# Retention block: the values of heads 1 to 3 as seven block products, made directly behind the key pair

### What does this kernel compute?

```python
def retention_mixer(h, w_in, out_g, w_out):
    proj = h @ w_in
    q = rotary(...); k = rotary(...)      # 256 columns per head
    v = proj[..., 2*dq:2*dq+dv]           # 512 columns per head
    g = proj[..., 2*dq+dv:]
    # scores with decay, times v: ret
    ret = rms_norm(ret, out_g)
    y = ret * silu(g)
    return y @ w_out
```

### What was edited?

For heads 1 to 3 the values (1024 inputs x 512 columns for 512 tokens) become one more 2 x 2 block product with seven products, each of 2 token blocks x 4 input blocks x 3 matmuls of 256 columns; head 0 stays plain. Weight forms are 1024 columns wide, so each takes two cells. The stage moves: the next head's values come directly behind the key pair, and the output features of this head behind them. GpSimd makes seven low parts of 1024 columns in place of four, VectorE four sums of 1024 columns and six additions in PSUM, ScalarE seven high parts in place of four and six copies. The rotation of the next head's queries and keys on VectorE is split in steps between them; the query pair's copy p5 goes ahead of the row split; and at the end of the block the additions to the row sum of the next norm come one place later.

```diff
+            if h in V_PAIRED:
+                half, odd = ((1, 0), (1, 1), (0, 0), (0, 1))[v]
+                u["rv", h, v] = [("b_w_in", 0, k, 2048 + 512 * h + 256 * half, 256) for k in range(odd, 8, 2)]
+            else:
+                u["bv", h, v] = [("b_w_in", 0, k, 2048 + 512 * h, 512) for k in (2 * v, 2 * v + 1)]
...
+    if key[0] == "rv":
+        return [[("w_lo", (key[0:2], "s3"))], [("w_lo", (key[0:2], "a22"))], [("w_lo", (key[0:2], "a11")), ("r_sum", (key[0:2], "s3"))],
+                [("w_lo", (key[0:2], "a12")), ("r_sum", (key[0:2], "s4"))]][second]
...
+V_ORDER = ("s1", "a11", "s2", "s4", "s3", "a22", "a12")
...
+def v_sum(P, h, name):
+
+    return {"s1": P.m["SQ"][:, 0:NXW], "s2": P.m["TMP"][:, 0:NXW], "s3": v_raw(P, h, "a21"), "s4": P.m["SQ"][:, 0:NXW]}[name]
...
+def pe_value_pair(P, e, h):
+
+    pair = ("rv", h)
+    for z in range(4):
+        listed(P, ("rv", h, z))
+    o = [bank(P, e, (("bv", h), j), True) for j in range(4)]
+    for name in V_ORDER:
+        cells(P, (pair, name), 2)
+
+    def product(name, b, out, first, ready=None):
+        key = (pair, name)
+        hi, lo = P.cell(key, NXW)
+        if ready:
+            e.wait_ge(*P.at(*ready))
+        if b == 0:
+            e.wait_ge(*P.at("w_lo", key))
+        for q in range(4):
+            if name in ("a11", "a12", "s4"):
+                k, c = 2 * q + (name != "a11"), slice(256 * (name == "s4") + 128 * b, 256 * (name == "s4") + 128 * b + 128)
+                rh, rl = P.H(k, 0)[:, c], P.H(k, 1)[:, c]
+            else:
+                form, c = {"s1": "t1", "s2": "t2", "s3": "t3", "a22": "t4"}[name], slice(128 * b, 128 * b + 128)
+                rh, rl = r_tx(P, q, 0, form)[:, c], r_tx(P, q, 1, form)[:, c]
+            w = slice(256 * q, 256 * q + 256)
+            e.matmul(out, rh, hi[:, w], start=first and q == 0, stop=False, skip_group_check=True)
+            e.matmul(out, rh, lo[:, w], start=False, stop=False, skip_group_check=True)
+            t = e.matmul(out, rl, hi[:, w], start=False, stop=q == 3, skip_group_check=True)
+        t.then_inc(*P.sig("prod", (pair, name, b)))
+        P.end["cell", key] = ("prod", (pair, name, 1))
+    chain, left, right = [o[b][:, 256:512] for b in range(2)], [o[b][:, 0:256] for b in range(2)], [o[b + 2][:, 0:256] for b in range(2)]
+    for b in range(2):
+        product("s1", b, right[b], True)
+    for b in range(2):
+        product("a11", b, chain[b], True)
+    for b in range(2):
+        product("s2", b, chain[b], False, ("ct", (pair, "p1", b)))
+    for b in range(2):
+        product("s4", b, right[b], False, ("ct", (pair, "p5", b)))
+    for b in range(2):
+        product("s3", b, chain[b], False, ("ct", (pair, "u2", b)))
+    for b in range(2):
+        product("a22", b, chain[b], False, ("c22", (pair, b)))
+        product("a12", b, left[b], False)
+    for j in range(4):
+        drop(P, (("bv", h), j))
...
 def pe_ret(P, e):
...
+        if h == 0:
+            for _ in tokens(P, e, ("bv", h), [("bv", h, u) for u in range(4)]):
+                pass
...
         drop(P, (name, "row"))
+        if h < 3:
+            pe_value_pair(P, e, h + 1)
...
             part(q, "p1")
+            part(q, "p5")
         act_row_split(P, e, name, 3, 2.0)
         if h < 3:
-            part(q, "p5")
             forms(q, "a22")
             part(q, "u2")
-            forms(k, "a11", "s1")
+            forms(k, "a11", "s1", "s2")
             act_row(P, e, name, False)
-            forms(k, "s2", "a12")
+            forms(k, "a12", "s3")
             part(k, "p1")
             y_high(h, 0)
-            forms(k, "s3")
             part(k, "p5")
+            forms(k, "s4")
             y_high(h, 1)
-            forms(k, "s4")
             part(k, "u2")
+            forms(k, "a22")
             y_high(h, 2)
-            forms(k, "a22")
+            value_forms(h + 1, "s1")
             y_high(h, 3)
-            hi_to(P, e, P.ahead(("bout", h, 0)))
+            value_forms(h + 1, "a11", "s2")
+            value_part(h + 1, "p5")
+            value_forms(h + 1, "s4")
+            value_part(h + 1, "p1")
+            value_forms(h + 1, "s3")
+            value_part(h + 1, "u2")
+            value_forms(h + 1, "a22")
             qk_split(h + 1, 0)
+            value_forms(h + 1, "a12")
+            value(h + 1, 2)
+            hi_to(P, e, P.index.get(("bout", h, 0), 0) + 1)
+            value(h + 1, 3)
+            value(h + 1, 0)
             qk_split(h + 1, 1)
+            value(h + 1, 1)
...
+    def value_sum(h, name):
+        key, dst = (("rv", h), name), v_sum(P, h, name)
+        a11, a12, a21, a22 = (v_raw(P, h, raw) for raw in ("a11", "a12", "a21", "a22"))
+        if name == "s1":
+            e.wait_ge(*P.at(*v_raw_in(P, h, "a21")))
+            e.wait_ge(*P.at(*v_raw_in(P, h, "a22")))
+            t = e.tensor_tensor(dst, a21, a22, ALU.add)
+        elif name == "s2":
+            e.wait_ge(*P.at(*v_raw_in(P, h, "a11")))
+            e.wait_ge(*P.at("r_sum", (("rv", h), "s1")))
+            e.wait_ge(*P.at("y_lo", (h - 1, 3)))
+            t = e.tensor_tensor(dst, v_sum(P, h, "s1"), a11, ALU.subtract)
+        elif name == "s3":
+            t = e.tensor_tensor(dst, a11, a21, ALU.subtract)
         else:
...
+            e.wait_ge(*P.at(*v_raw_in(P, h, "a12")))
+            e.wait_ge(*P.at("r_sum", (("rv", h), "s2")))
+            e.wait_ge(*P.at("w_lo", (("rv", h), "s1")))
+            t = e.tensor_tensor(dst, a12, v_sum(P, h, "s2"), ALU.subtract)
+        t.then_inc(*P.sig("r_sum", key))
...
+            if h < 3 and i == 0:
+                value_sum(h + 1, "s1")
             if h == 3 and i in (1, 3):
                 add(2, *((2, 1) if i == 1 else (3, 0)))
             if i:
                 y_low(i - 1)
         P.end["ps", (name, "row")] = ("y_norm", (h, 3))
+        if h < 3:
+            right(k)
         y_low(3)
         if h == 3:
             add(2, 3, 1)
         if h < 3:
-            right(k)
-            turned(h + 1, 0)
+            turned(h + 1, 0, "first")
+            value_sum(h + 1, "s2")
             upper(k)
-            turned(h + 1, 1)
+            value_sum(h + 1, "s4")
+            value_sum(h + 1, "s3")
+            turned(h + 1, 0, "second")
+            value_c(h + 1, "c12", 0)
+            value_c(h + 1, "c12", 1)
+            turned(h + 1, 0, "low")
+            value_c(h + 1, "c22", 0)
+            value_c(h + 1, "c22", 1)
+            turned(h + 1, 1, "first")
+            value_low(h + 1, 2)
+            value_low(h + 1, 3)
+            value_c(h + 1, "c11", 0)
+            turned(h + 1, 1, "second")
+            value_c(h + 1, "c11", 1)
+            value_low(h + 1, 0)
+            turned(h + 1, 1, "low")
+            value_low(h + 1, 1)
+            e.wait_ge(*P.at("w_lo", (("rv", h + 1), "s4")))
         for mp in range(1 if h == 2 else 4):
+            if h < 3 and mp == (0 if h == 2 else 2):
+                sums(("bg", 2 * h + 2), "s1")
+            if h < 2 and mp == 3:
+                sums(("bg", 2 * h + 2), "s2")
             for z in range(2):
                 m = 2 * mp + z
                 add(h, mp, z)
                 if h == 3 and m:
-                    dve_x(P, e, after, m - 1)
-    dve_x(P, e, after, 7)
+                    dve_x_lo(P, e, after, m - 1)
+                    if 1 < m < 7:
+                        dve_acc(P, e, after, m - 1)
+        if h == 2:
+            sums(("bg", 2 * h + 2), "s2")
+    dve_x_lo(P, e, after, 7)
+    dve_acc(P, e, after, 6)
+    dve_acc(P, e, after, 7)
...
+            for name in V_ORDER:
+                key = (("rv", h + 1), name)
+                hi, lo = P.cell(key, NXW)
+                e.wait_ge(*P.at("w_hi", key))
+                e.tensor_tensor(lo, v_raw(P, h + 1, name) if name[0] == "a" else v_sum(P, h + 1, name), hi.bitcast(F),
+                                ALU.subtract).then_inc(*P.sig("w_lo", key))
+            P.lo_n = P.index.get(("rv", h + 1, 3), 0) + 1
```

More of the change, by code:

```diff
@@ L31 @@
 R_PAIRS = [("bg", i) for i in range(8)] + [("qk", i) for i in range(2, 8)]
+V_PAIRED = (1, 2, 3)
 def r_columns(pair):
@@ L77, in weight_units @@
         for v in range(4):
-            u["bv", h, v] = [("b_w_in", 0, k, 2048 + 512 * h, 512) for k in (2 * v, 2 * v + 1)]
+            if h in V_PAIRED:
[3 more added lines that the diff above has]
+                u["bv", h, v] = [("b_w_in", 0, k, 2048 + 512 * h, 512) for k in (2 * v, 2 * v + 1)]
         for mp in range(4):
@@ L319, in drop @@
     P.free.append(P.slot["ps", key])
-PAIRED_UNITS = ("dns", "ups", "rp")
+PAIRED_UNITS = ("dns", "ups", "rp", "rv")
 def pair_kind(pair):
@@ L1339, in r_s5 @@
 def r_s5(P, pair):
-    if pair[0] == "bg":
+    if pair[0] == "bg" or pair[1] % 2:
         return P.m["RX", "G", F][:, 5120:5376]
-    return (P.SQ(0) if pair[1] % 2 else r_ta(P, 3))[:, 0:256]
+    return r_ta(P, 3)[:, 0:256]
 def r_sum(P, pair, name):
@@ L1400, in pe_row_pair, with v_raw, v_raw_in @@
     P.cell_n += 1
```

(167 more changed lines are left out.)

### What did one profiled run look like?

One profiled execution on the slowest core, in us unless ns is written; L12 is line 12 of the kernel. 1 busy time (PEld: TensorE's weight loads), 2 busy tenths in 40 slices (PEclk: granted clock), 3 DMA queues, 4 the chain that ended last, 5 costly groups with the idle time before them and its releaser, 6 DMA issues.

```text
span 2098.7 us, 31298 instructions
## 1 busy us (share of the span) xinstructions
PE 2079.6 (99%) x11739; PEld 1815.0 (86%) x11739; DVE 1436.8 (68%) x2363; ACT 1135.1 (54%) x1874; POOL 1213.0 (58%) x757
## 2 busy tenths in 40 slices
PE   9999999999999999999999999999999999999999
PEld 7867889889898989888899898888887888899998
DVE  7973886767586666776776684897577325885773
ACT  6564654654553536456646544446877435645642
POOL 3514666874686657645658844655433554838843
PEclk9999999999999999999999999999999999999999
DMA  4203233333323132232233325322222243333232
GB/s 168 71 11 96 94 94 101 101 101 109 117 62 116 62 105 77 94 98 91 91 101 105 107 89 182 101 81 81 71 62 70 95 138 91 101 101 101 91 109 93
DMA packets 57685, 200.79 MB, mean 96 GB/s; under 512 B 6400, under 2 KB 7168, under 8 KB 57280
## 3 DMA queue, kind: packets, MB, share of 16 engines
q1 hardware_dynamic: 56816, 197.46, 29.7%
q10 hardware_dynamic: 720, 1.34, 0.2%
HBM read 194.32 MB, written 4.19 MB: 95 GB/s over the span
## 4 chain that ended last, share of the span: by engine, by line
PE 58%; DVE 2%; ACT 1%; issue 1%; ACTq 0%; DVEq 0%
PE ps L421 13%; PE ps L422 13%; PE ps L423 13%; PE ps L724 5%; PE ps L726 5%; PE ps L725 5%; PE ps L451 1%; PE ps L449 1%; PE ps L450 1%; PE ps L2789 1%; PE ps L2774 0%; PE ps L2801 0%; DVE G L1851 0%; PE ps L2776 0%; PE ps L2798 0%
## 5 line engine op out<-in xcount | busy, mean ns | idle before, releaser
L399 POOL TENSOR_TENSOR WL<-WS,WH 128x1024 fp32r<-128x1024 f32 (+1 forms) x248 | 586.6, 2369 | 537.8 <-ACT WH L389 537.2
L421 PE MATMUL ps<-H,WH 128*128 128x512 f32 (+2 forms) x1264 | 493.0, 390 | 2.3 <-DVE H L629 1.8
L422 PE MATMUL ps<-H,WH 128*128 128x512 f32 (+2 forms) x1264 | 490.7, 388 | 0.0
L423 PE MATMUL ps<-H,WL 128*128 128x512 f32 (+2 forms) x1264 | 490.5, 388 | 0.0
L1236 POOL TENSOR_TENSOR WL<-WS,WH 128x512 fp32r<-128x512 f32 x232 | 311.8, 1357 | 243.2 <-ACT WH L847 241.7
L389 ACT ACTIVATE WH<-WS 128x1024 fp32r<-128x1024 f32 (+2 forms) x250 | 256.9, 1030 | 169.9 <-PE ps L423 87.9
L421 PEld LDWEIGHTS ps<-H,WH 128*128 128x128 f32 (+1 forms) x1264 | 237.0, 188 | 52.0 <-issue 3.1
L423 PEld LDWEIGHTS ps<-H,WL 128*128 128x128 f32 (+1 forms) x1264 | 236.9, 187 | 49.4
L422 PEld LDWEIGHTS ps<-H,WH 128*128 128x128 f32 (+1 forms) x1264 | 237.1, 188 | 46.2
L421 PE MATMUL ps<-G,WH 128*128 128x512 f32 x496 | 193.8, 391 | 2.8 <-DVE G L2508 1.4
L422 PE MATMUL ps<-G,WH 128*128 128x512 f32 x496 | 193.1, 389 | 0.0
(11 more groups left out here) (378 smaller groups left out, 4811.8 us busy)
## 6 DMA issues: line engine op xcount, KB each, us to landing
WS<-in_w SPq DMA_DIRECT2D x337, 512.0 KB, 3.5
WS<-in_w SPq DMA_DIRECT2D x24, 384.0 KB, 3.0
xs<-X SPq DMA_DIRECT2D x1, 2048.0 KB, 6.9
X<-xs SPq DMA_DIRECT2D x8, 256.0 KB, 3.7
out<-X SPq DMA_DIRECT2D x8, 256.0 KB, 2.0
X<-in_sg SPq DMA_DIRECT2D x1, 1344.0 KB, 5.8
X<-in_x ACTq DMA_DIRECT2D x4, 256.0 KB, 5.8
X<-in_x SPq DMA_DIRECT2D x4, 256.0 KB, 5.5
```

What stands on the lines that cost most here:

```text
L399: e.tensor_tensor(lo, raw, hi.bitcast(F), ALU.subtract).then_inc(*P.sig("w_lo", i))
L421: e.matmul(out, lh, rh, start=start, stop=False)
L422: e.matmul(out, lh, rl, start=False, stop=False)
L423: return e.matmul(out, ll, rh, start=False, stop=stop)
```

### How fast was the old version?

| | |
|---|---|
| time, median of 3 | 2102.02 us (2100.73 to 2102.22) |
| the profiled execution | 2100.51 us, span 2098.7 us |
| TensorE matmuls busy | 2079.6 us, 99% |
| TensorE weight loads busy | 1815.0 us, 86% |
| VectorE busy | 1436.8 us, 68% |
| ScalarE busy | 1135.1 us, 54% |
| GpSimd busy | 1213.0 us, 58% |
| one low part of 1024 columns on GpSimd, mean | 2.37 us |
| VectorE's rotation add of 512 columns over SBUF, undisturbed (at 753.00 us) | 0.68 us |
| granted TensorE clock | 1.0 over the whole span |

### What was predicted before the run?

TensorE was taken to bound the retention block. From 2102.0 us, 4.9 us of matmul work and 0.8 us of copy waits came off and 3.0 us of feeding waits were added: 2099.3 us, between 2094.5 and 2105.0.

### Faster or slower?

Slower: a run takes 1.1% more time than it did.

The changed kernel takes 2124.5 us, median of five executions, against 2102.0 us: 1.0106 times as long, 95% interval 1.0092 to 1.0120. It is slower by 22 us. The profiled execution took 2124.47 us, with a span of 2122.7 us. One of the five executions took 8352 us at a mean granted clock of 0.513; it is left out of the ratio, and its cause was not studied.

What follows compares the result with a forecast made beforehand.

Steps and rivals of the forecast that it cites:

- TensorE's own work: Value block: 168 matmuls of 256 columns take 20.2 us instead of 21.8, gaining 1.6 us a head, 4.9 for three heads.
- The moves beside the block product: Query pair's copy p5 ahead of the row split: removes most of the 0.8 us TensorE waited for ScalarE's copies.
- The feeding: Value block: GpSimd's low parts, colliding with VectorE's operations over SBUF, cost 1 us of waits a head, 3 us.
- GpSimd's rate: Value block: seven low parts of 1024 columns, about 2.4 us each, take GpSimd 17 us within 20.2 us.
- VectorE's added work: Value block: VectorE makes three sums of 1024 columns, about 1.2 us each, between GpSimd's operations, 3.6 us.
- The case named for a slower kernel: GpSimd and VectorE alternate through the block; heads wait 3.5 us or more, about 2107 us; slower by over 0.2%: 0.21.

### Why was the prediction wrong?

The prediction was 2099.3 us with a range up to 2105.0, no change likeliest; measured were 2124.5 us, slower. The main cause of the outcome: in the key pair and the value block VectorE's operations with both inputs in SBUF are held up by GpSimd's operations of 1024 columns (2.4 to 2.9 us for 0.7 us of own work), and what TensorE needs from VectorE stands behind them. TensorE waits 22.4 us, 19.9 us of it for VectorE in these places of the three heads, single waits up to 2.95 us, and behind them it runs at the lower clock level. With GpSimd's low parts of the values cut to a quarter of their columns and nothing else changed, an operation on y took 0.79 us where it had taken 2.41 us, and the kernel took 2098.9 us. With each low part made in two halves, nothing left out, it took 1.33 us, and the kernel 2112.9 us.

- **TensorE's own work: right.** 168 matmuls of 256 columns were put at 20.2 us in place of 21.8 us. With the short low parts, and so no wait inside the block, it lasted 20.2 us. That is 4.9 us less for three heads.
- **The moves beside the block product: too small, and not all kept.** Only ScalarE's earlier copy p5 of the query pair was counted, as 0.8 us of waits less. With plain values in the new place and the other moves kept but the split of the rotation, the kernel took 2095.2 us, 5.5 us less than before: the waits for that copy are gone, TensorE waits for the key pair's addition c22 0.2 us a head or less in place of 0.7, and its idle time between 560 and 1000 us falls from 5.6 to 1.5 us. Which move gave how much was not tried one by one. In the changed kernel the three waits for p5 are gone too, but three of 0.7 us for another copy of ScalarE came up in the key pair, 2.0 us in all. They stand behind VectorE's sum s1 and are gone in the kernel without the sums.
- **The feeding: this step failed.** It read "I put 1 us of waits a head, 3 us". The collision of GpSimd and VectorE was seen, but it was priced as GpSimd's lost time (21 to 22 us of operations in 20.2 us), and it was VectorE that lost. Of the three sums put at 1.2 us each, two took 1.21 us and one 3.42 us; the fourth, s1, was not in the sum and took 2.38 us in the key pair. Over 560 to 1000 us TensorE stood idle for 23.7 us against 1.5 us with plain values in the new place: 22.2 us more, 7.4 us a head. The row it was read from, VectorE's operation of 2.51 us in place of 0.68 us at 743.25, was harmless before because TensorE needed nothing from VectorE just then: its next wait came at 822.95. GpSimd's operations had 1024 columns there before the change as well. The change put the additions for the values behind such operations, and s1 into the key pair: with plain values in the new place c22 started at 641.54, just ahead of an operation on y that took 2.56 us; in the changed kernel s1 made the stream on VectorE late, and c22 stood behind such an operation and started at 645.67.
- **GpSimd's rate: not the cause at first.** None of the three large waits of a head (for c22 of the key pair, for the bank that the rotation frees, for c22 of the values) was released by GpSimd, which stood idle for 4.05 us up to 652.04, at the start of the block, until the next sum was made. With its low parts made in halves, the same elements in slightly more time, the kernel took 11.5 us less (10 us by the ratios). It is the next limit, though: its low parts then caused 4.9 us of waits. How much of the rest is still the length of one operation, and how much the sum of both engines' work on SBUF, is open.
- **VectorE's added work: part of the load, not enough alone.** Without the four sums the kernel took 2104.0 us, still 9 us above the plain values in the new place. And an order on VectorE that serves TensorE's needs first took 2121.0 us: the waits for VectorE that had been 19.9 us fell to 1.1 us, and 15 us of waits for low parts came up. Other orders were not tried.
- **The case named for a slower kernel was half right.** It had GpSimd and VectorE alternate all through the block and TensorE wait 3.5 us a head for low parts, 2107 us in all. The alternation was there, but in the changed kernel TensorE waited for VectorE's work and not for low parts, 7.4 us a head, and the clock came on top.

### What carries over to other kernels?

When a change puts more work on VectorE or GpSimd, look at every VectorE operation with both inputs in SBUF that can fall beside a GpSimd operation, and price it at the length of that operation (here 2.4 to 2.9 us for 0.7); then ask what TensorE needs from behind it in VectorE's order. The same hold-up cost nothing where TensorE needed nothing behind it. An arithmetic saving of 7% in a stage of 22 us, 1.6 us, is gone with a single hold-up that TensorE waits for. And test a restructuring and the change of order that comes with it apart: here the new place and its moves were worth 5.5 us, and the block product in it cost about 28 us.

### What was not expected of the hardware?

- The granted clock fell in runs with single waits of 1.9 us and more: short by 12 us in sum in the changed kernel, 5 us with the sums left out (waits up to 1.9 us), 8.5 us with the other order on VectorE (waits up to 3.0 us), 22 us with waits up to 5.7 us put into the kernel with plain values. With 18.6 us of idle time in the stretch of 560 to 1000 us, the longest wait 1.6 us, it did not fall in the profiled execution; the other three of that kernel had 0.998 to 0.999 in the mean. The Trainium skill, in "TensorE: Matmul & The Clock Gate", section "What's actually happening", says that a gate sets the array's clock by how busy the engine has been recently; by that rule, the traces agree: the clock fell behind TensorE's longest waits, with the block product of the values and without it.
- At the lower level the plain values' matmuls of 512 columns start 0.427 us apart (read in the kernel with the waits put in, between 655.96 and 657.24, three matmuls), against 0.227 us.
- In the same kernel three multiplications of 512 columns on VectorE took 2.15 us with GpSimd idle and 6.32 us beside its low parts, with the same operands and code.
